# A paged-attention stage: added rotary scores read earlier, softmax steps on other pages, value products in two blocks

## The chip, the cores and the metric

The kernel runs on one core of a Trainium2 chip. The metric is the device time of one execution in microseconds; where several runs of a kernel are shown, their median counts.

## What is computed

One inference step of a two-layer decoder: an even layer (gated linear attention beside multi-head latent attention, MLA) and an odd layer (a gated recurrence), for a prompt of 1024 tokens and a sample group of 8 batches with 8 new tokens each. The change lies in the sample group's attention over its cached pages. Each batch has 32 pages of 128 tokens; a page holds 256 latent values and 32 unrotated rotary key values per token. Cut to what matters:

```python
def page_step(carry, p):
    phys = page_table[:, p]
    pos = p * PAGE_SIZE + jnp.arange(PAGE_SIZE)
    k, v = mla_keys(ckv_pool[layer, phys], kr_pool[layer, phys], pos, w_ukv, kh_norm)
    s = jnp.einsum('bqhd,bkhd->bhqk', q, k, preferred_element_type=F32)
    return update(carry, s, v), None          # running maximum, sum and weighted values

# mla_keys: keys of 8 heads (64 from the latents, 32 rotary ones shared by the heads),
# normalised over their 96 values, and the rotary part turned by the position
```

## The kernel before, in words

The program is a sequence of stages written engine by engine; within a stage each engine runs its own list in order, and semaphores tie the lists together. The stage of this case is the function `paged` (L1479 on). It starts near 700 us of the profiled span and ends near 1322 us.

It goes through 256 pages, 32 for each of 8 batches; four pages make a **group** (64 groups). The order of the work on each engine is that of its Python loop over the page number `p`. For one page:

- **SyncE** loads groups of pages (`load_group`, L1309): per page one DMA for the latents (128 KB) and one for the rotary keys (16 KB). The latents have room for 16 groups, so from the third batch on a group's load waits until the value products of the group 16 before it are done (`valued`).
- **GpSimd** squares a group's rotary keys (L1563) and turns them by their positions (`keys`, L1564 to L1570), two groups ahead.
- **TensorE**, loop at L1651: on a page with `p % 4 == 2` it first transposes a group's turned rotary keys (`turn_keys`, L1585 to L1589, into `pg_r`); then it transposes the page two ahead (`turn`, L1598), makes the page's keys and scores (`expand`, 12 products, L1618, into `pg_k`), and on `p % 4 == 2` the rotary scores of a group (`rope`, L1605, also into `pg_r`). Transposed keys and rotary scores lie in the same accumulator, so `turn_keys` waits until VectorE has read the rotary scores of the group before: `pe.wait_ge(rope_added, g - 1)`.
- **ScalarE** copies the transposed latents to a high part (`high`, L1678), squares the keys (L1685) and copies the scores (L1689).
- **VectorE**, loop at L1808: `low(p + 2)` (the low part of the latents, L1730), `sums(p)` (the sums of the squared keys, L1735), on `p % 4 == 0` `add_rope` (it adds the rotary scores to the scores of the group that has just ended, L1742, and tells it by `rope_added`), on `p % 4 == 3` `sum_keys` (L1748, which lets GpSimd go on).

When a batch has gone through its 32 pages, its **softmax steps** are spread over the pages of the next batch by the table `AT`. Its numbers say on which page after the end a step stands; page 0 is the first page of the next batch, and since 32 is a multiple of four, page 0, 4, 8, ... are those with `add_rope` and page 2, 6, 10, ... those with `turn_keys`. The steps on VectorE: `key` and `guess` (start of an inverse root), three `root` steps (L1764 to L1766 each), four `scale` (L1771), four `biggest` (L1778, L1783), `maximum` (L1791 to L1794), four `shift` (L1799), `add` (L1803). On TensorE: `turn` (a transposition of the maxima, L1638), `spread` (L1641), the products with the values (`values`, L1629, into `pg_o`; four blocks of two groups each), `fold` (L1647). On ScalarE: the exponential of the correction (L1695, on the page of `maximum`, where it waits for VectorE), four `exp` (L1699), `keep` (L1704). A step comes last in its page's list on each engine. The first batch has no ended batch beside it; seven batches have; the last batch's steps come with no pages beside them.

Behind the stage, `finish_even` and the odd layer follow unchanged.

Of the kernel before, what the change touches and what calls it, by code (L numbers as in the profile page):

```python
# [63 lines left out]
GP = 4  # L64
# [1414 lines left out]
def paged(c, d, WQ, qhl, QR, M, ACC, table, rotp, cp, kr, pages_in):  # L1479
# [3 lines left out]
    U = NPG // GP  # L1483
    NG = NB * U
    NPAGES = NG * GP
# [2 lines left out]
    MAGIC = 0x5F3759DF  # L1488
    WIDE = HM // 2 * NOPE
    Q4 = NPG // 4  # L1490
    AT = {"key": 1, "guess": 2, "root": (3, 4, 5), "scale": (6, 7, 8, 9), "biggest": (10, 11, 12, 13), "turn": 14,
          "maximum": 15, "spread": 17, "shift": (18, 19, 20, 21), "exp": (19, 20, 21, 22), "values": (24, 26, 28, 30),
          "keep": 31, "fold": 33, "add": 34}
    LAST = 35
    with ExitStack() as ctx:
        kg = c.sb(ctx, "kg", [P, GP, ROPE])
        ka = c.sb(ctx, "ka", [P, GP, ROPE])
# [16 lines left out]
        fold = c.sb(ctx, "fold", [P, HQ])  # L1514
# [23 lines left out]
        with nc.Block() as block:  # L1538
# [45 lines left out]
            def _(pe):  # L1584
# [37 lines left out]
                def values(b, s):  # L1622
                    g = U * b + s
                    if s == 0:
                        pe.wait_ge(prepared, 1)
                        pe.wait_ge(exped, 4 * b + 4)
                    for j in range(GP):
                        w = HALVES[j % 2]
                        mm = pe.matmul(po[w, 0:KVL + 1], s1[:, b % 2, s * GP + j, :], cp[:, g % R, j, :],  # L1629
                                       start=(s == 0 and j < 2), stop=(s == U - 1 and j >= 2))  # L1630
                    mm.then_inc(valued, 1)

                def after(b, l):
                    if l == AT["turn"]:
                        pe.wait_ge(mg_made, b + 1)
                        if b >= 1:
                            pe.wait_ge(added, b)
                        pe.transpose(po[0:HQ, 0:P], mg[:, 0, :], c.ident[:, :]).then_inc(max_turned, 1)  # L1638
                    if l == AT["spread"]:
                        pe.wait_ge(diag_made, b + 1)  # L1640
                        pe.matmul(po[:, P:P + HQ], c.ones[0:HQ, :], dg[:, :], start=True, stop=True).then_inc(spread, 1)  # L1641
                    if l in AT["values"]:
                        for s in range(2):
                            values(b, 2 * AT["values"].index(l) + s)
                    if l == AT["fold"]:
                        pe.wait_ge(values_kept, b + 1)
                        pe.matmul(po[0:HQ, 0:KVL + 1], fold[:, :], av[:, :], start=True, stop=True).then_inc(folded, 1)  # L1647
# [73 lines left out]
            def _(dve):  # L1721
# [15 lines left out]
                def add_rope(g):  # L1737
                    b, s = g // U, g % U
                    dve.wait_ge(roped, g + 1)
                    dve.wait_ge(scores_kept, GP * (g + 1))  # L1740
                    part = s1[:, b % 2, s * GP:(s + 1) * GP, :]
                    dve.tensor_tensor(part, part, prs[:, 0:GP * HQ].rearrange("p (g n) -> p g n", g=GP), ALU.add)\  # L1742
                       .then_inc(rope_added, 1)
# [62 lines left out]
                low(0)  # L1806
                low(1)
                for p in range(NPAGES + LAST):  # L1808
                    if p + 2 < NPAGES:
                        low(p + 2)  # L1810
                    if p < NPAGES:
                        sums(p)
                    if p % GP == 0 and GP <= p <= NPAGES:
                        add_rope(p // GP - 1)
                    if p < NPAGES and p % GP == 3:
                        sum_keys(p // GP)
                    for b, l in ended(p):
                        after(b, l)
# [769 lines left out]
```

## Time and profile before

| | us |
|---|---|
| median of 3 runs | 1898.48 (1895.51 to 1901.16) |
| the profiled execution's own time | 1899.87 |
| its span, first to last instruction | 1897.9 |
| TensorE matmul busy | 1724.8 (91%) |
| VectorE busy | 1003.9 (53%) |
| ScalarE busy | 764.6 (40%) |
| GpSimd busy | 388.0 (20%) |
| mean granted TensorE clock | 0.958 |

Busy times are shares of the span of one execution. The time of an execution is a little longer than the span. The page's engine shares are means over stages with different limits; what the change is worth is read from the stage between 700 and 1322 us alone.

### The profile page before, as it was taken

To read this page: it belongs to the slowest core of one execution; us is meant where nothing else is said; L and a number is where in the kernel's file an instruction comes from. 1 tells how busy PE (TensorE), PEld (TensorE's weight loads), DVE (VectorE), ACT (ScalarE), POOL (GpSimd) and SP (SyncE) were. 2 spreads that over 40 slices of the span, in tenths; PEclk is the share of its full clock that TensorE was granted. 3 is DMA by queue.
4 is the path that set the end of the run, shared out by engine and by line. 5 is a ranking of instruction groups with operands and counts; after the bars stand their busy time and mean duration, and the time that the engine had idled before them with its cause. 6 is when DMAs were issued, how large, how long until landed. Compare 5 with 4: busy or idle time off the path is not lost. (4 is left out here: it accounts for less than half of the span.)

```text
span 1897.9 us, 31055 instructions
## 1 busy us (share of the span) xinstructions
PE 1724.8 (91%) x10727; PEld 1458.8 (77%) x10727; DVE 1003.9 (53%) x1881; ACT 764.6 (40%) x1618; POOL 388.0 (20%) x596
## 2 busy tenths in 40 slices
PE   6999898779799879999999999995997999999799
PEld 5897698545366649988889888883886898898587
DVE  3311610756566645757658667675425465657511
ACT  5313520425345415545445444452322555454100
POOL 1000000422211322322322222220102113224200
PEclk9999898889899979999999999997998999999899
DMA  5112122220100033122312222211521010103221
GB/s 180 51 53 69 46 80 94 85 84 13 71 1 1 1 88 89 48 55 54 86 51 60 77 54 73 67 36 34 172 84 47 25 50 25 50 25 120 87 67 56
DMA packets 127645, 118.96 MB, mean 63 GB/s; under 512 B 47489, under 2 KB 109778, under 8 KB 127122
## 3 DMA queue, kind: packets, MB, share of 16 engines
q1 hardware_dynamic: 122802, 109.61, 19.6%
q10 hardware_dynamic: 4704, 7.59, 1.1%
q8 instruction: 77, 1.26, 0.3%
q14 instruction: 62, 0.51, 0.1%
HBM read 98.23 MB, written 18.91 MB: 62 GB/s over the span
## 5 line engine op out<-in xcount | busy, mean ns | idle before, releaser
L1618 PE MATMUL pg_k<-keys_queries,latents_high 128*128 128x288 f32 x2048 | 375.8, 305 | 0.0
L1618 PEld LDWEIGHTS pg_k<-keys_queries,latents_high 128*128 128x128 f32 x2048 | 296.0, 189 | 0.4 <-issue 0.4
L1735 DVE TENSOR_REDUCE ss<-sq_p 128x8 f32<-128x512 f32 x256 | 174.8, 683 | 145.3 <-ACT sq_p L1685 144.8
L2199 PE MATMUL rg_z<-x_odd_high,rg_w_parts 128*128 128x364 f32 (+1 forms) x960 | 241.7, 331 | 8.5 <-DVE x_odd_low L213 8.5
L1685 ACT ACTIVATE sq_p<-pg_k 128x512 f32<-128x512 f32 x256 | 153.1, 598 | 230.6 <-PE pg_k L1618 222.2
L1618 PE MATMUL pg_k<-keys_queries,latents_low 128*128 128x288 f32 x1024 | 219.9, 296 | 0.0
L2199 PEld LDWEIGHTS rg_z<-x_odd_high,rg_w_parts 128*128 128x128 f32 x960 | 171.6, 189 | 10.7 <-issue 10.1
L1618 PEld LDWEIGHTS pg_k<-keys_queries,latents_low 128*128 128x128 f32 x1024 | 163.7, 188 | 0.0
L2199 PE MATMUL rg_z<-x_odd_low,rg_w_parts 128*128 128x364 f32 (+1 forms) x480 | 158.3, 330 | 0.0
L1730 DVE TENSOR_TENSOR latents_low<-pg_c,latents_high 128x256 fp32r<-128x256 f32 x256 | 107.8, 421 | 49.6 <-ACT latents_high L1678 45.7
L1678 ACT ACTIVATE latents_high<-pg_c 128x256 fp32r<-128x256 f32 x256 | 99.8, 390 | 60.6 <-PE pg_c L1598 60.3
L446 PE MATMUL pz<-w_even_high,x_even_high 128*128 128x512 f32 (+5 forms) x288 | 108.8, 378 | 10.8 <-DVE w_even_low L213 6.6
L1563 POOL TENSOR_TENSOR ksq<-kr 128x128 f32<-128x128 f32 x64 | 30.3, 473 | 393.5 <-DVE ssr L1748 253.3
L446 PE MATMUL pz<-w_even_low,x_even_high 128*128 128x512 f32 (+5 forms) x288 | 105.8, 367 | 0.0
L446 PE MATMUL pz<-w_even_high,x_even_low 128*128 128x512 f32 (+5 forms) x288 | 105.7, 367 | 0.0
L1598 PE MATMUL pg_c<-ident,cp 128*128 128x128 f32 x512 | 100.4, 278 | 3.0 <-PEq L1346 2.5
L213 DVE TENSOR_TENSOR w_even_low<-w_even,w_even_high 128x512 fp32r<-128x512 f32 (+2 forms) x40 | 24.5, 621 | 132.6 <-ACT w_even_high L208 132.3
L2214 PE MATMUL rg_z<-x_odd_high,rg_w_parts 128*128 128x512 f32 x288 | 83.4, 405 | 10.7 <-DVE x_odd_low L213 10.7
L2199 PEld LDWEIGHTS rg_z<-x_odd_low,rg_w_parts 128*128 128x128 f32 x480 | 90.9, 189 | 0.6
L1598 PEld LDWEIGHTS pg_c<-ident,cp 128*128 128x128 f32 x512 | 64.6, 141 | 19.3 <-issue 13.7
L1185 PE MATMUL att_s<-KT,QT 96*128 96x512 f32 (+3 forms) x192 | 76.9, 529 | 0.9 <-PEq L936 0.9
L2214 PEld LDWEIGHTS rg_z<-x_odd_high,rg_w_parts 128*128 128x128 f32 x288 | 55.4, 194 | 25.4 <-DVE x_odd_low L213 12.6
(384 smaller groups left out, 3261.6 us busy)
## 6 DMA issues: line engine op xcount, KB each, us to landing
cp<-in_cache_ckv SPq DMA_DIRECT2D x256, 128.0 KB, 2.0
w_even<-in_w_in_even SPq DMA_DIRECT2D x24, 256.0 KB, 2.6
wu<-in_w_in_odd SPq DMA_DIRECT2D x10, 512.0 KB, 4.0
wg<-in_w_in_odd SPq DMA_DIRECT2D x10, 512.0 KB, 5.0
kr<-in_cache_kr SPq DMA_DIRECT2D x256, 16.0 KB, 1.8
out_w<-in_w_out_even SPq DMA_DIRECT2D x8, 512.0 KB, 5.1
out_res<-in_x_p SPq DMA_DIRECT2D x8, 512.0 KB, 4.4
mid_x_mid<-out_y SPq DMA_DIRECT2D x8, 512.0 KB, 2.9
```

The lines of the kernel that those rows point to most:

```text
L213: return dve.tensor_tensor(low, whole, high.bitcast(F32), ALU.subtract)
L446: mm = pe.matmul(z[0:rows(i), 0, 0:n], x[:, k, cols(i)], w[:, m % PARTS, 0:n], start=(k == 0 and part == 0), stop=(k == KC - 1 and part == 2))
L1185: mm = pe.matmul(heads(n)[:, e, a:a + w], QT[:, h + e, cols(i)], KT[:, h + e, a:a + w], start=True, stop=True)
L1563: pool.tensor_tensor(ksq[:, g % KQ], kr[:, g % KR], kr[:, g % KR], ALU.mult)
L1598: mm = pe.transpose(pc[p % 2][:, k, :], cp[:, g % R, j, k * P:(k + 1) * P], c.ident[:, :])
L1618: mm = pe.matmul(pk[p % 2][:, a, 0:WIDE + HQ // 2], w[:, p % CS, k, :], WQ[:, b % 2, k, s, a, :], start=(m == 0 and k == 0), stop=(m == 2 ...
L1678: act.activation(ch[:, p % CS, :, :], pc[p % 2][:, :, :], ACT.Copy).then_inc(high_kept, 1)
L1685: act.activation(sq[:, p % 2, :, :].rearrange("p (a h) w -> p a (h w)", a=2), pk[p % 2][:, :, 0:WIDE], ACT.Square, scale=QKD ** -0.5).then ...
L1730: dve.tensor_tensor(cl[:, p % CS, :, :], pc[p % 2][:, :, :], ch[:, p % CS, :, :].bitcast(F32), ALU.subtract).then_inc(low_kept, 1)
L1735: dve.tensor_reduce(ss[:, p // NPG % 2, p % NPG, :], sq[:, p % 2, :, :], X, ALU.add).then_inc(summed, 1)
L2199: mm = pe.matmul(pz[z][:, j, 0:m], w[:, k, :], x[:, k, t0:t0 + m], start=(k == 0 and part == 0), stop=(k == KC - 1 and part == 2))
L2214: mm = pe.matmul(pz[t % 2][:, n, :], xs_[t % 2][:, k, :], v[q][:, n * 512:(n + 1) * 512], start=(q == 0 and p == 0), stop=(q == LAST and p ...
```

## The change

Three edits, all in `paged`:

1. On VectorE, `add_rope` moves from behind `low(p + 2)` and `sums(p)` to the start of its page's list.
2. The table `AT` puts steps on other pages: `key`, `guess` and the first two `root` steps one page earlier (the third stays on page 5, so none is on page 4), `turn`, `maximum`, `spread`, `shift` and `exp` one page later, `keep` one earlier. `scale`, `biggest`, `fold` and `add` stay.
3. The value products of a batch come in two blocks of four groups, on pages 25 and 29, in the place of four blocks of two groups on pages 24, 26, 28 and 30.

No instruction is added or removed, and no tile changes.

```diff
--- before.py
+++ after.py
@@ -1488,10 +1488,11 @@
     MAGIC = 0x5F3759DF
     WIDE = HM // 2 * NOPE
     Q4 = NPG // 4
-    AT = {"key": 1, "guess": 2, "root": (3, 4, 5), "scale": (6, 7, 8, 9), "biggest": (10, 11, 12, 13), "turn": 14,
-          "maximum": 15, "spread": 17, "shift": (18, 19, 20, 21), "exp": (19, 20, 21, 22), "values": (24, 26, 28, 30),
-          "keep": 31, "fold": 33, "add": 34}
+    AT = {"key": 0, "guess": 1, "root": (2, 3, 5), "scale": (6, 7, 8, 9), "biggest": (10, 11, 12, 13), "turn": 15,
+          "maximum": 16, "spread": 18, "shift": (19, 20, 21, 22), "exp": (20, 21, 22, 23), "values": (25, 29),
+          "keep": 30, "fold": 33, "add": 34}
     LAST = 35
+    RUN = U // len(AT["values"])
     with ExitStack() as ctx:
         kg = c.sb(ctx, "kg", [P, GP, ROPE])
         ka = c.sb(ctx, "ka", [P, GP, ROPE])
@@ -1640,8 +1641,8 @@
                         pe.wait_ge(diag_made, b + 1)
                         pe.matmul(po[:, P:P + HQ], c.ones[0:HQ, :], dg[:, :], start=True, stop=True).then_inc(spread, 1)
                     if l in AT["values"]:
-                        for s in range(2):
-                            values(b, 2 * AT["values"].index(l) + s)
+                        for s in range(RUN):
+                            values(b, RUN * AT["values"].index(l) + s)
                     if l == AT["fold"]:
                         pe.wait_ge(values_kept, b + 1)
                         pe.matmul(po[0:HQ, 0:KVL + 1], fold[:, :], av[:, :], start=True, stop=True).then_inc(folded, 1)
@@ -1806,12 +1807,12 @@
                 low(0)
                 low(1)
                 for p in range(NPAGES + LAST):
+                    if p % GP == 0 and GP <= p <= NPAGES:
+                        add_rope(p // GP - 1)
                     if p + 2 < NPAGES:
                         low(p + 2)
                     if p < NPAGES:
                         sums(p)
-                    if p % GP == 0 and GP <= p <= NPAGES:
-                        add_rope(p // GP - 1)
                     if p < NPAGES and p % GP == 3:
                         sum_keys(p // GP)
                     for b, l in ended(p):
```

What moves, on VectorE, pages 2 to 4 after the third end (L1730 is `low`, L1735 `sums`, L1803 `add`, L1760 and L1761 `guess`, L1748 `sum_keys`, L1764 to L1766 a `root` step, L1742 `add_rope`). Before:

```order
L1803 SCALAR_TENSOR_TENSOR ACC<-ACC,corr,pg_o 64x257
L1760 TENSOR_SCALAR rk_p<-ss 128x256
L1761 TENSOR_SCALAR rk_p<-rk_p 128x256
L1730 TENSOR_TENSOR latents_low<-pg_c,latents_high 128x256
L1735 TENSOR_REDUCE ss<-sq_p 128x8
L1748 TENSOR_REDUCE ssr<-ksq 128x4
L1764 TENSOR_TENSOR ra<-rk_p 128x256
L1765 SCALAR_TENSOR_TENSOR ra<-ra,ss 128x256
L1766 SCALAR_TENSOR_TENSOR rk_p<-ra,rk_p 128x256
L1730 TENSOR_TENSOR latents_low<-pg_c,latents_high 128x256
L1735 TENSOR_REDUCE ss<-sq_p 128x8
L1742 TENSOR_TENSOR s<-s,pg_r 128x256
```

With the change (its lines are one higher: L1731 is `low`, L1743 `add_rope`, L1765 to L1767 a `root` step):

```order
L1804 SCALAR_TENSOR_TENSOR ACC<-ACC,corr,pg_o 64x257
L1765 TENSOR_TENSOR ra<-rk_p 128x256
L1766 SCALAR_TENSOR_TENSOR ra<-ra,ss 128x256
L1767 SCALAR_TENSOR_TENSOR rk_p<-ra,rk_p 128x256
L1731 TENSOR_TENSOR latents_low<-pg_c,latents_high 128x256
L1736 TENSOR_REDUCE ss<-sq_p 128x8
L1749 TENSOR_REDUCE ssr<-ksq 128x4
L1765 TENSOR_TENSOR ra<-rk_p 128x256
L1766 SCALAR_TENSOR_TENSOR ra<-ra,ss 128x256
L1767 SCALAR_TENSOR_TENSOR rk_p<-ra,rk_p 128x256
L1743 TENSOR_TENSOR s<-s,pg_r 128x256
L1731 TENSOR_TENSOR latents_low<-pg_c,latents_high 128x256
```

Before, one `root` step, `low` and `sums` stand between `sum_keys` and `add_rope`; now one `root` step alone does, another stands on page 2 behind `add`, and `low` comes behind `add_rope`.

On TensorE, around the first value block of the first ended batch (L1629 the value products, L1589 `turn_keys`, L1598 `turn`, L1618 `expand`). Before, from the block of page 24 to page 26:

```order
L1629 MATMUL pg_o<-cp,s 64x257 x8
L1598 MATMUL pg_c<-ident,cp 128x128 x2
L1618 MATMUL pg_k<-keys_queries,latents_high 128x288 x4
L1618 MATMUL pg_k<-keys_queries,latents_low 128x288 x2
L1618 MATMUL pg_k<-keys_queries,latents_high 128x288 x4
L1618 MATMUL pg_k<-keys_queries,latents_low 128x288 x2
L1589 MATMUL pg_r<-ident,krr_p 128x128
L1598 MATMUL pg_c<-ident,cp 128x128 x2
```

With the change, pages 25 and 26 (L1619 `expand`, L1630 the value products, L1590 `turn_keys`, L1599 `turn`):

```order
L1619 MATMUL pg_k<-keys_queries,latents_high 128x288 x4
L1619 MATMUL pg_k<-keys_queries,latents_low 128x288 x2
L1619 MATMUL pg_k<-keys_queries,latents_high 128x288 x4
L1619 MATMUL pg_k<-keys_queries,latents_low 128x288 x2
L1630 MATMUL pg_o<-cp,s 64x257 x16
L1590 MATMUL pg_r<-ident,krr_p 128x128
L1599 MATMUL pg_c<-ident,cp 128x128 x2
```

Before, a block of eight products (two groups) stands ahead of page 25; now one of sixteen (four groups) stands behind page 25, right ahead of `turn_keys` of page 26. In the trace each of these products shows as two.

## Rows read from the trace of the kernel before

**Rows 1.** Windows view, stage after batch one: PE, PEld, DVE, ACT, POOL busy, clock

```profile
768.00:1293.00 525.00, 509.32 (x3781) 461.16 (x3779) 358.33 (x781) 256.07 (x767) 138.92 (x330) 1.00 0.23 59
```

**Rows 2.** Waits view, 700 to 1300 us: total, times, longest

```profile
PEld pg_r L1589 <- POOLq L1572: 13.9, 14, 1.1
PEld pg_r L1589 <- issue: 11.8, 35, 0.6
PEld pg_o L1629 <- issue: 6.9, 28, 0.3
PEld pg_o L1638 <- DVEq L1785: 3.0, 7, 0.4
```

**Rows 3.** Timeline of TensorE, first end, page 26: start us, length us

```profile
824.08 0.43 PE L1618 MATMUL pg_k<-keys_queries,latents_low 128*128 128x288 f32 x2
824.35 0.27 PE L1589 MATMUL pg_r<-ident,krr_p 128*128 128x128 f32 x1
824.60 0.77 PE L1618 MATMUL pg_k<-keys_queries,latents_high 128*128 128x288 f32 x4
```

**Rows 4.** Timeline of TensorE, first end, page 22

```profile
814.03 0.42 PE L1618 MATMUL pg_k<-keys_queries,latents_low 128*128 128x288 f32 x2
814.48 0.30 PE L1589 MATMUL pg_r<-ident,krr_p 128*128 128x128 f32 x1
814.77 0.78 PE L1618 MATMUL pg_k<-keys_queries,latents_high 128*128 128x288 f32 x4
```

**Rows 5.** Timeline of VectorE, pages around the third end

```profile
918.89 0.28 DVE L1748 TENSOR_REDUCE ssr<-ksq 128x4 f32<-128x128 f32 x1
919.09 0.41 DVE L1730 TENSOR_TENSOR latents_low<-pg_c,latents_high 128x256 fp32r<-128x256 f32 x1
...
920.71 0.41 DVE L1742 TENSOR_TENSOR s<-s,pg_r 128x256 f32<-128x256 f32 x1
```

**Rows 6.** Timeline of VectorE, third end, pages 2 to 4

```profile
924.56 0.69 DVE L1735 TENSOR_REDUCE ss<-sq_p 128x8 f32<-128x512 f32 x1 [0.95 <-ACT sq_p L1685]
925.16 0.47 DVE L1803 SCALAR_TENSOR_TENSOR ACC<-ACC,corr,pg_o 64x257 f32<-64x257 f32 x1
...
927.60 0.42 DVE L1764 TENSOR_TENSOR ra<-rk_p 128x256 f32<-128x256 f32 x1
...
929.19 0.42 DVE L1730 TENSOR_TENSOR latents_low<-pg_c,latents_high 128x256 fp32r<-128x256 f32 x1
...
930.12 0.41 DVE L1742 TENSOR_TENSOR s<-s,pg_r 128x256 f32<-128x256 f32 x1
930.45 0.42 DVE L1764 TENSOR_TENSOR ra<-rk_p 128x256 f32<-128x256 f32 x1
...
931.83 0.42 DVE L1730 TENSOR_TENSOR latents_low<-pg_c,latents_high 128x256 fp32r<-128x256 f32 x1
```

**Rows 7.** Timeline of TensorE, third end, page 6

```profile
930.68 0.30 PE L1589 MATMUL pg_r<-ident,krr_p 128*128 128x128 f32 x1 [0.94 <-POOLq L1572]
```

**Rows 8.** Timeline of TensorE, first end, pages 10 and 18

```profile
788.16 0.42 PE L1618 MATMUL pg_k<-keys_queries,latents_low 128*128 128x288 f32 x2
789.02 0.30 PE L1589 MATMUL pg_r<-ident,krr_p 128*128 128x128 f32 x1 [0.43 <-DVE s L1742]
...
806.45 0.30 PE L1589 MATMUL pg_r<-ident,krr_p 128*128 128x128 f32 x1 [0.71 <-DVE s L1742]
```

**Rows 9.** Timeline of ScalarE, first end, page 15

```profile
804.31 0.20 ACT L1695 ACTIVATE corr<-mt 64x1 f32<-64x1 f32 x1 [1.80 <-DVE mt L1793]
```

**Rows 10.** Timeline of TensorE, first end, page 24: a value block

```profile
820.59 1.96 PE L1629 MATMUL pg_o<-cp,s 128*64 128x257 f32 x16
822.48 0.44 PE L1598 MATMUL pg_c<-ident,cp 128*128 128x128 f32 x2
```

**Rows 11.** Timelines of GpSimd and TensorE, first end, pages 28 to 30

```profile
832.00 0.47 POOL L1570 TENSOR_TENSOR krr_p<-ka,kb 128x128 f32<-128x128 f32 x1
...
836.18 0.27 PE L1589 MATMUL pg_r<-ident,krr_p 128*128 128x128 f32 x1
```

## The prediction

> **What bounds the kernel now.** I read the windows view first. Between 768 and 1293 us, the seven batches that have an ended batch's softmax steps beside them, TensorE is busy for 509.3 of 525.0 us at a granted clock of 1.00; VectorE for 358, ScalarE for 256, GpSimd for 139 [rows 1]. So TensorE's own list sets this stage. Only idle time of TensorE can be won, or start-up time between its instructions.
>
> The waits view tells where it idles: nearly all at `turn_keys` (L1589), under three names, "POOLq" 14 times, "issue" 35 times, and VectorE's `add_rope` (L1742) [rows 2, 8]. I hold that it is one wait, for `rope_added`. On page 6 after the third end `add_rope` ends at 930.12 + 0.41 = 930.53 [rows 6], and `turn_keys` starts 0.15 later, at 930.68, though the profile names GpSimd [rows 7].
>
> The timeline gives the price. Behind a value block, where VectorE has caught up, the last keys of a page and the first of the next stand 824.60 - 824.08 = 0.52 us apart with `turn_keys` between them [rows 3]. On an ordinary page it is 814.77 - 814.03 = 0.74 [rows 4]. So **every group pays 0.22 us** for a late `add_rope`. On page 10 the start of `turn_keys` is 789.02 - 788.16 = 0.86 behind the last keys in the place of 0.27 [rows 3, 8]: 0.59, and 0.04 behind it, 0.63 in all. There the profile's bracket says 0.43, so a bracket plus 0.2 is the loss: 0.91 on page 18 [rows 8], 1.14 on page 6 [rows 7].
>
> **The change, part by part.** The sum is made against the profiled execution, 1899.87 us, 1.4 above the median of 1898.48; I take the saving off the median.
>
> *`add_rope` first.* On a quiet page it now follows `sum_keys` at 919.09, where `low` started, in the place of 920.71: 1.6 us earlier [rows 5]. `turn_keys` lacked 0.2, so the ordinary wait is gone. `low` is pushed back by 0.33, the step from `add_rope` to the next instruction [rows 6]; VectorE idled longer than that ahead of `sums` (0.95 in one such place [rows 6]), and the low part is wanted only two pages on, so I cost it at nothing; without that idle time it would cost up to 0.33 a group. Places: seven in the first batch (7 x 0.22 = 1.5), pages 13 and 21 of each end (0.44), page 1 of the first end (0.22; at later ends `fold` stands there and covers it). On page 9 `low` and `sums`, 930.12 - 929.19 = 0.93 [rows 6], no longer stand ahead of it; the stall lacked 0.59, so all 0.63 goes.
>
> *Maximum off page 15.* `maximum` stood ahead of the `add_rope` of page 16. It now comes behind it on page 16, and the 0.91 of page 18 goes. `spread` itself moves from page 17 to 18 and costs the same. `maximum` also holds ScalarE for 1.80 us [rows 9], now one page later, two pages ahead of the copy of the turned keys that `rope` on page 18 waits for. ScalarE is busy 256/525 = 49% [rows 1], so in two pages of 525/224 = 2.3 us on the mean it could win back 2.4, more than the 1.80. The cost lies between nothing and 0.9 (half of the hold); I take 0.15, near the lower end, since pages without a step are shorter than the mean. Net 0.76.
>
> *Root steps off page 4.* This is the tight place, worked in the times of the third end [rows 6]. `add` starts at 925.16, as before, and hands over 0.08 before its end, as `add_rope` does (930.53 against 930.45): at 925.55. The first `root` takes 931.83 - 930.45 = 1.38, to 926.93. `low` and `sums` take 0.93, to 927.86; `sum_keys` 919.09 - 918.89 = 0.20 [rows 5], to 928.06. The second `root` runs beside GpSimd, 929.19 - 927.60 = 1.59, to 929.65. `add_rope` is done 0.41 later, 930.06, and `turn_keys` can start at 930.21. Undisturbed it would start at 930.68 - 1.10 = 929.58 (the bracket's 0.94 and the 0.16 between 0.43 and 0.59 [rows 7, 8]): it still stalls 0.63. And `low`, now behind `add_rope`, ends at 930.40; TensorE's transposition after next waits for it until 930.55, some 0.2 more. So 0.8 stays of 1.14: **0.34 saved at each of six ends**. At the first end there is no `add` (0.39 less): about 0.45 stays, 0.7 saved. Bounds: all of 1.14 stays, or none of it.
>
> In this step the row says that GpSimd beside it costs a `root` 0.21 us (1.59 against 1.38). The Trainium skill, page "SBUF — State Buffer", section "SBUF: two separate sides", has a harsher rule: VectorE instructions with two SBUF inputs and GpSimd instructions take one pair of ports as an exclusive lock, and the later one waits for the whole of the other. By that rule alone the saving would be 12.5, as the third rival below works out; the row speaks against it, and the sum goes by the row.
>
> *The turned maxima.* `turn` waits on page 14 for the last `biggest`: 3.0 us in seven places at the weight load [rows 2]. A page later it should not wait. Between 0 and 0.4 each; I take the middle, 0.2, since a start-up of its own may stay.
>
> *Value blocks.* Sixteen shown products take 822.48 - 820.59 = 1.89 us [rows 10], and that stays. A block's start-up, 6.9/28 = 0.25 at the weight load, goes with each block saved [rows 2]. At `turn_keys` the same view names 11.8/35 = 0.34 [rows 2] where 0.22 is lost; by that share 0.25 is 0.16. Two blocks less save 0.32 an end (bounds 0 and 0.5). VectorE and ScalarE stand still for 3.9 us in the place of 2.0; they are ahead there, so this costs nothing.
>
> *The tail.* The last batch's steps, from 1293 us on, keep their order and have no pages beside them: nothing.
>
> **Sum.** Each end: 0.63 + 0.44 + 0.76 + 0.34 + 0.2 + 0.32 = 2.69. Six ends 16.1; the first one 2.69 + 0.22 + 0.36 = 3.3; the first batch 1.5. Together **20.9 us**, so 1898.5 - 20.9 = **1877.6 us**. With single terms off by some tenths, 17 to 25 saved.
>
> **Rivals.**
>
> *VectorE later than my ledger.* All of the 1.14 stays on page 6 (2.0 + 0.7 = 2.7 lost) and ScalarE's hold costs 0.5 more at seven ends (3.5): 14.7 saved, 1883.8. For it: two `root` steps and `add` now follow each other closely. Against: VectorE has 30% free in the stage [rows 1].
>
> *The named waits are real.* "issue" is start-up time of TensorE and "POOLq" is GpSimd [rows 2]. Then only what is named `add_rope` goes. 0.22 stays in 7 places of the first batch, in five of every end and one more, 43 x 0.22 = 9.5, and page 6 gives nothing (2.7): 8.7 saved, 1889.8. Against: the 0.15 us between 930.53 and 930.68.
>
> *Root steps held by GpSimd.* The three instructions of the `root` on page 3 each wait for a whole GpSimd instruction, 0.47 [rows 11]: 1.41 in the place of 0.21, 1.2 more at seven ends, 8.4: 12.5 saved, 1886.0.
>
> *My ledger is too strict.* Nothing stays on page 6 (6 x 0.8 + 0.45) and ScalarE's hold is free (1.0): 27.2 saved, 1871.3.
>
> *Pages arrive late: slower.* A group's load waits for value products of the group 16 before it. The first block moves from page 24 to 25. Before, GpSimd has the turned keys at 832.00 + 0.47 = 832.47, and `turn_keys` of page 30 wants them at 836.18: 3.7 us to spare [rows 11], 15.6 behind the block's start at 820.59 [rows 10]. With the change that stretch holds one block's products more (1.9) and one page less (2.3 on the mean): the spare stays. If loads land later by more than 3.7 us, each further microsecond is paid at six ends; from 7.2 us later on (3.7 + 20.9/6) the change is slower, at 8.5 us by 7.9, 1906.4. Against it: every load starts at most one page later, and SyncE then finds four groups free at once.
>
> **How the numbers follow.** A difference under 0.3%, 5.7 us, can't be told from none here. Forecast 0.68; VectorE later 0.12; named waits 0.07; root held 0.02; ledger too strict 0.07; late pages 0.04, half of it slower and half within 0.3%. Of the named waits 0.01 counts as no difference, since 8.7 lies near the limit. Faster 0.95, same 0.03, slower 0.02. The range takes the forecast, the later VectorE and the strict ledger, 1871 to 1885; the rest is left out.
>
> **What would show it.** Right: "issue" and "POOLq" at `turn_keys` nearly gone from the waits; the 0.74 of a quiet page at 0.52; on page 6 a wait of 0.5 to 0.8, named `add_rope` or GpSimd, with the transposition behind it held by `low`; a wait at `rope` on page 18 under 0.3; value blocks of 32 shown products in some 3.8 us; TensorE's idle time between 768 us and the stage's last page down from 15.7 to about 6. Wrong: 0.74 unchanged (named waits), a new wait at `turn` or `expand` for `low` on quiet pages, or `turn_keys` of page 30 waiting for GpSimd behind DMA.

## The result and the profile after

The changed kernel takes **1871.88 us** (median of 4 runs, 1868.09 to 1873.87) against 1898.28 (4 runs, 1895.51 to 1901.16) for the kernel before, measured with it: the ratio is 0.9848, 95% interval 0.9827 to 0.987. That is 26.4 us by the medians (whose own ratio, 0.9861, lies within the interval); the forecast was 20.9. By the ratio, 0.9848 x 1898.5 = 1869.6 us, just under the range given, 1871 to 1885. The sign came as forecast and so did most of the mechanism on the pages; the size did not.

The page of after, span and engine shares:

```profile
span 1868.2 us, 31034 instructions
PE 1712.4 (92%) x10727; PEld 1461.3 (78%) x10727; DVE 995.8 (53%) x1881; ACT 762.5 (41%) x1618; POOL 388.2 (21%) x596
```

The windows view of after, over the seven batches with an ended batch beside them (columns as in [rows 1], then DMA share and GB/s):

```profile
767.40:1269.80 502.40, 499.81 (x3781) 463.83 (x3780) 356.27 (x781) 253.75 (x767) 139.45 (x330) 1.00 0.24 61
```

Same instructions, same clock, 22.6 us shorter. TensorE's idle time fell from 15.7 [rows 1] to 2.6 us, where about 6 was forecast; its busy time fell by 9.5 as well. Part of a start-up lies inside the length that a row shows for matmuls (two value blocks of 1.96 [rows 10] against one of 3.69 below), and so does most of a short delay: on the quiet page before, the last keys' row ends at 814.03 + 0.42 = 814.45, only 0.03 ahead of `turn_keys` [rows 4], where 0.22 was lost. Idle time alone would have told little over half.

The waits view of after, 700 to 1300 us:

```profile
PEld pg_r L1590 <- issue: 11.1, 26, 0.7
PEld pg_o L1630 <- issue: 6.7, 21, 3.5
PE pg_r L1590 <- DVE s L1743: 2.3, 6, 0.5
```

"POOLq" at `turn_keys` [rows 2] is gone, though GpSimd's list is what it was. "issue" is hardly smaller in sum, 11.1 us against 11.8, in 26 places for 35, so this sign of the forecast did not come. The trace tells them apart by page: none is left on a quiet page; 19 of 0.39 us stand behind a value block or behind `fold`, and the seven of page 6 make up 3.8. The six behind `fold` were among the 35 before, as long as now: they never belonged to `add_rope`.

TensorE's timeline, first end, page 22 and then the second value block with the `turn_keys` behind it:

```profile
810.61 0.43 PE L1619 MATMUL pg_k<-keys_queries,latents_low 128*128 128x288 f32 x2
810.88 0.27 PE L1590 MATMUL pg_r<-ident,krr_p 128*128 128x128 f32 x1
810.99 0.38 PE L1599 MATMUL pg_c<-ident,cp 128*128 128x128 f32 x2
811.12 0.77 PE L1619 MATMUL pg_k<-keys_queries,latents_high 128*128 128x288 f32 x4
...
830.29 3.69 PE L1630 MATMUL pg_o<-cp,s 128*64 128x257 f32 x32
833.92 0.33 PE L1590 MATMUL pg_r<-ident,krr_p 128*128 128x128 f32 x1
```

The quiet page now reads 811.12 - 810.61 = 0.51, where 0.74 stood [rows 4].

The tight place, third end, VectorE from page 2 to page 4 in after:

```profile
917.35 0.69 DVE L1736 TENSOR_REDUCE ss<-sq_p 128x8 f32<-128x512 f32 x1 [0.95 <-ACT sq_p L1686]
...
920.83 0.41 DVE L1765 TENSOR_TENSOR ra<-rk_p 128x256 f32<-128x256 f32 x1
921.28 0.51 DVE L1766 SCALAR_TENSOR_TENSOR ra<-ra,ss 128x256 f32<-128x256 f32 x1
921.82 0.57 DVE L1767 SCALAR_TENSOR_TENSOR rk_p<-ra,rk_p 128x256 f32<-128x256 f32 x1
922.43 0.42 DVE L1743 TENSOR_TENSOR s<-s,pg_r 128x256 f32<-128x256 f32 x1
922.76 0.42 DVE L1731 TENSOR_TENSOR latents_low<-pg_c,latents_high 128x256 fp32r<-128x256 f32 x1
```

And TensorE there, page 6:

```profile
922.99 0.30 PE L1590 MATMUL pg_r<-ident,krr_p 128*128 128x128 f32 x1 [0.46 <-DVE s L1743]
923.33 0.41 PE L1599 MATMUL pg_c<-ident,cp 128*128 128x128 f32 x2
```

From `sums` to `add_rope` it is 922.43 - 917.35 = 5.08 us; the ledger had 929.65 - 924.56 = 5.09 [rows 6]. `turn_keys` starts 922.99 - (922.43 + 0.42) = 0.14 behind it, and the transposition 0.15 behind the end of `low` (922.76 + 0.42): both steps as written.

Where the time went, from the profiled spans (1897.9 and 1868.2), cut at the stage's first and last key product (L1618 before, L1619 after), at the odd layer's first projection product and at the first product of its output weights:

| | before | after | saved |
|---|---|---|---|
| up to the stage | 702.2 | 702.9 | -0.8 |
| pages of the stage | 590.6 | 566.8 | **23.7** |
| last steps, then `finish_even` | 161.8 | 160.4 | 1.4 |
| odd layer, to its output weights | 295.8 | 290.4 | **5.4** |
| rest | 147.6 | 147.7 | 0.0 |

The pages gave 2.8 more than the forecast. The 5.4 of the odd layer come from a place that the change does not touch. These two are what the experiments are about. The other two differences, -0.8 and 1.4, lie within what the later runs of either kernel and of its variants show there: 698.9 to 703.9 us up to the stage, 160.2 to 162.6 for the last steps and `finish_even`.

### The profile page after: what moved, and what is told of

It is laid out like the page before. It is cut to its first block and busy times, and to the rows that moved or that the text cites. A ratio compares the mean times of both kernels' runs of the same rounds, so it can differ in the third digit from the quotient of the medians.

```text
span 1868.2 us, 31034 instructions
## 1 busy us (share of the span) xinstructions
PE 1712.4 (92%) x10727; PEld 1461.3 (78%) x10727; DVE 995.8 (53%) x1881; ACT 762.5 (41%) x1618; POOL 388.2 (21%) x596
## 5 line engine op out<-in xcount | busy, mean ns | idle before, releaser
L1619 PE MATMUL pg_k<-keys_queries,latents_high 128*128 128x288 f32 x2048 | 376.1, 306 | 0.0
L1619 PEld LDWEIGHTS pg_k<-keys_queries,latents_high 128*128 128x128 f32 x2048 | 296.1, 189 | 0.5 <-issue 0.4
L1619 PE MATMUL pg_k<-keys_queries,latents_low 128*128 128x288 f32 x1024 | 220.1, 296 | 0.0
L1619 PEld LDWEIGHTS pg_k<-keys_queries,latents_low 128*128 128x128 f32 x1024 | 163.7, 188 | 0.0
L1731 DVE TENSOR_TENSOR latents_low<-pg_c,latents_high 128x256 fp32r<-128x256 f32 x256 | 107.5, 420 | 49.5 <-ACT latents_high L1679 45.4
L1599 PE MATMUL pg_c<-ident,cp 128*128 128x128 f32 x512 | 98.7, 275 | 1.5 <-PEq L1346 0.8
L2215 PE MATMUL rg_z<-x_odd_high,rg_w_parts 128*128 128x512 f32 x288 | 83.0, 405 | 11.1 <-DVE x_odd_low L213 11.1
L1599 PEld LDWEIGHTS pg_c<-ident,cp 128*128 128x128 f32 x512 | 67.8, 141 | 10.2 <-issue 2.8
L2215 PEld LDWEIGHTS rg_z<-x_odd_high,rg_w_parts 128*128 128x128 f32 x288 | 55.6, 194 | 25.2 <-DVE x_odd_low L213 12.2
```

The source lines that it names most:

```text
L1599: mm = pe.transpose(pc[p % 2][:, k, :], cp[:, g % R, j, k * P:(k + 1) * P], c.ident[:, :])
L1619: mm = pe.matmul(pk[p % 2][:, a, 0:WIDE + HQ // 2], w[:, p % CS, k, :], WQ[:, b % 2, k, s, a, :], start=(m == 0 and k == 0), stop=(m == 2 ...
L1731: dve.tensor_tensor(cl[:, p % CS, :, :], pc[p % 2][:, :, :], ch[:, p % CS, :, :].bitcast(F32), ALU.subtract).then_inc(low_kept, 1)
L2215: mm = pe.matmul(pz[t % 2][:, n, :], xs_[t % 2][:, k, :], v[q][:, n * 512:(n + 1) * 512], start=(q == 0 and p == 0), stop=(q == LAST and p ...
```

## The experiments

**Theory A**: only the pages gain; the odd layer's 5.4 are chance of the runs, from a clash there that has nothing to do with the change. **Rival B**: the change alters how the odd layer's weights arrive, and earns the 5.4. And on the pages: which part of the change is worth what, against the terms of the sum.

In the odd layer each block has three long convolution instructions on VectorE (`xc`, L2343), each with a short one behind it, and GpSimd casts a block's weights (L2155) as soon as they have landed. For `xc` TensorE waits 6.4 us in four places in the profile of before, two of them of about 2 us, and 1.6 us in two places after. Before, around one of the two blocks with a 2 us wait, VectorE and GpSimd:

```profile
1564.83 1.04 POOL L2155 CAST rg_w_parts<-wu 128x1024 fp32r<-128x1024 f32 x1 [20.68 <-DMA wx<-in_rg_w_x]
1564.84 2.11 DVE L2343 SCALAR_TENSOR_TENSOR xc<-up,rg_vecs,xc 128x1024 f32<-128x1024 f32 x1
...
1565.95 3.20 POOL L213 TENSOR_TENSOR rg_w_parts<-wu,rg_w_parts 128x1024 fp32r<-128x1024 f32 x1
...
1566.99 2.25 DVE L2343 SCALAR_TENSOR_TENSOR xc<-us,rg_vecs,xc 128x64 f32<-128x64 f32 x1
```

After, a block without one:

```profile
1540.66 1.28 DVE L2344 SCALAR_TENSOR_TENSOR xc<-up,rg_vecs,xc 128x1024 f32<-128x1024 f32 x1
1540.71 2.13 POOL L2156 CAST rg_w_parts<-wu 128x1024 fp32r<-128x1024 f32 x1 [20.68 <-DMA wx<-in_rg_w_x]
1541.98 0.94 DVE L2344 SCALAR_TENSOR_TENSOR xc<-us,rg_vecs,xc 128x64 f32<-128x64 f32 x1
```

The cast and the long `xc` start within 0.05 us of each other, and whichever is second is stretched: `xc` from 1.28 to 2.11, or the cast from 1.04 to 2.13. In the first case GpSimd's next instruction also overlaps the short `xc`, which then takes 2.25 in the place of 0.28: VectorE loses 0.83 + 1.97 = 2.80 us in all. In the second case the short `xc` takes 0.94, a loss of 0.66. Only in the first case does TensorE wait, some 2 us at `rg_g` (L2207).

### The parts of the change, one at a time

**e1_rope_first**: edit 1 alone.

```diff
+                    if p % GP == 0 and GP <= p <= NPAGES:
+                        add_rope(p // GP - 1)
                     if p + 2 < NPAGES:
                         low(p + 2)
                     if p < NPAGES:
                         sums(p)
-                    if p % GP == 0 and GP <= p <= NPAGES:
-                        add_rope(p // GP - 1)
```

> Edit 1 alone: add_rope at the start of its page's list, table and value blocks as before. In the two profiles the pages' stretch (first to last key product) went from 590.6 to 566.8 us. Theory (TensorE pays for a late add_rope at turn_keys in every group, whatever the wait is named): the quiet 0.74 us becomes 0.52, the stalls on pages 10 and 18 go, and the stretch falls by 16 to 20 us; on page 6 the stall shrinks but part of it moves on to the low part two pages later. Rival (the waits named issue and POOLq are real): only those named add_rope go, 8 us at most.

Measured: 1890.45 us (7 runs) against 1906.54 (22 runs), ratio 0.9926 [0.9899, 0.9953]. The pages take 576.9 us in the profile. Its waits view, 700 to 1300 us:

```profile
PEld pg_c L1598 <- issue: 12.7, 39, 0.4
PEld pg_o L1629 <- issue: 12.1, 39, 3.5
PEld pg_c L1598 <- DVE latents_low L1730: 4.8, 14, 0.5
PEld pg_r L1589 <- issue: 3.8, 13, 0.4
```

At `turn_keys` 13 short "issue" waits are left of 35 (six of them behind `fold`, as before), and no "POOLq": nearly all of both names stood for the late `add_rope`. But `low` is late in its place, at the transposition `turn` (L1598), for 0.5 us at each of the seven ends: on page 7, where VectorE comes out of three `root` steps in a row, on pages 3 to 5. `low` behind `add_rope` is free only where VectorE has the slack. I had expected 16 to 20 us for the pages; page 7 (3.4 us at the seven ends) and page 14, where `turn` waits 1.8 longer for the last `biggest`, are what is missing.

**e2_steps_moved**: the table alone, four value blocks kept.

```diff
-    AT = {"key": 1, "guess": 2, "root": (3, 4, 5), "scale": (6, 7, 8, 9), "biggest": (10, 11, 12, 13), "turn": 14,
-          "maximum": 15, "spread": 17, "shift": (18, 19, 20, 21), "exp": (19, 20, 21, 22), "values": (24, 26, 28, 30),
+    AT = {"key": 0, "guess": 1, "root": (2, 3, 5), "scale": (6, 7, 8, 9), "biggest": (10, 11, 12, 13), "turn": 15,
+          "maximum": 16, "spread": 18, "shift": (19, 20, 21, 22), "exp": (20, 21, 22, 23), "values": (24, 26, 28, 30),
```

> Edit 2 alone: softmax steps on the pages of the change, add_rope where it was, four value blocks on pages 24, 26, 28, 30 (keep on 31). Theory: quiet groups keep their 0.74; page 18 gains some 0.5 an end, page 14 some 0.2, page 6 loses up to 0.5 an end because two root steps now stand ahead of low, sums and add_rope: 0 to 4 us saved. Rival (the table is what brings the gain, the place of add_rope is second): 10 us or more.

Measured: 1900.57 (10 runs), ratio 0.9965 [0.9948, 0.9982]; pages 585.8 us. The steps alone do not cure page 6: with `add_rope` still behind `low` and `sums`, its page interval (the start of one page's key products to the next's) grows from 3.05 to 3.50 us at the six later ends.

**e3_two_blocks**: the value blocks alone.

```diff
-          "maximum": 15, "spread": 17, "shift": (18, 19, 20, 21), "exp": (19, 20, 21, 22), "values": (24, 26, 28, 30),
+          "maximum": 15, "spread": 17, "shift": (18, 19, 20, 21), "exp": (19, 20, 21, 22), "values": (25, 29),
...
```

(The lines left out are those of `RUN`, as in the change.)

> Edit 3 alone: value products in two blocks of four groups on pages 25 and 29. Theory by the changed kernel's trace: two blocks cost 7.54 us an end in the place of 8.12, so 7 x 0.58 = 4 us. Rival, as the prediction priced it (a start-up of 0.16 for each block saved): 2.2 us. Second rival: a longer block lets ScalarE and VectorE run dry and a wait appears behind it: nothing, or slower.

Measured: 1901.72 (10 runs), ratio 0.998 [0.9964, 0.9997]; pages 587.9 us.

**b2_before_again**: the kernel before once more, a single run.

> The kernel before, unchanged, looked at once more. Theory (what was won behind the paged stage, 605 to 598 us in the two profiles, is a meeting of GpSimd's cast with VectorE's convolution in the odd layer that comes or stays away with the landing time of a weight load, and has nothing to do with the change): the pages' stretch is 590.6 again within 0.5, but the part behind it differs by 2 us or more from 605, and the 2 us waits of TensorE for xc are at other blocks or fewer. Rival (the part behind goes with the kernel): 605 within 0.5, with the same two waits.

Measured: 1908.93 us; pages 591.9, 1.3 more than in the first profile, all of it in the stage's first two page intervals: they take 5.6 to 7.1 us together over all the profiles, whatever the kernel. Without these two the same kernel repeats to some tenths: 584.9 in both profiles of before. Against b2 the pages save 15.0 by e1, 6.1 by e2 and 3.9 by e3; without the first two intervals 14.3, 4.8 (up to 4 was expected) and 4.1, together 23.2.

The whole change saved 23.7 in the first pair (23.8 without them), so the parts add up nearly; but they are not independent of each other. The intervals of the seven ends show it. On page 18 e1 alone saves 5.6 us, as much as the whole change, and e2 alone 3.8: either edit takes that stall away. On page 6 e1 saves 5.0 and the whole change only 2.6: next to `add_rope` in its new place the moved `root` steps cost 2.4 there. What edit 2 buys beside e1 is page 7 (3.4), page 9 (1.0) and page 14 with page 15 (3.4), 5.3 net of that loss.

In the odd layer b2 took 302.3 us where the first profile of the same kernel had 295.8. Its waits view over that layer, and GpSimd and VectorE in one of its blocks:

```profile
PE rg_g L2207 <- DVE xc L2343: 10.1, 6, 2.1
```

```profile
1509.27 1.04 POOL L2155 CAST rg_w_parts<-wu 128x1024 fp32r<-128x1024 f32 x1 [40.88 <-DMA wx<-in_rg_w_x]
...
1509.29 2.09 DVE L2343 SCALAR_TENSOR_TENSOR xc<-up,rg_vecs,xc 128x1024 f32<-128x1024 f32 x1
```

The same kernel thus differs from itself by 6.5 us there: five waits of about 2 us in the place of two.

### The odd layer's clash taken away

**b3_cast_waits** and **a3_cast_waits**: before and after, each with GpSimd's cast held until VectorE has done the block's convolution.

```diff
                     split(1, 64 * i + 64, 4 * i)
+                    pool.wait_ge(conv, 2 * i + 2)
                     split(0, 64 * i + 64, 4 * i + 2)
+                    pool.wait_ge(conv, 2 * i + 3)
```

> The kernel before, with one wait added in the odd layer: GpSimd's cast of a block's weights (L2155) starts only when VectorE's convolution of the block beside it is done. Theory (the cast and the last long convolution instruction start within some 0.1 us of each other; if the cast is first, the convolution instruction takes 2.1 us in the place of 1.28 and TensorE waits 2 us for it; if it is second, the cast and the short instruction behind it are slow): no 2 us wait of TensorE for xc is left, and the odd part, 290 to 305 us in the six profiles so far, falls to 283 to 288, below the best of them. Rival (the waits come from the landing of the weights itself): the odd part stays between 290 and 305, with waits elsewhere. The paged stretch stays at 590 to 592.

> The changed kernel with the same wait in the odd layer. Theory: the odd part is that of the kernel before with the wait, within 1 us, the paged stretch 566 to 568, and the whole difference between the two is the paged stage's, 23 to 26 us. Rival (the change itself gains behind the paged stage): the difference is 28 us or more.

Measured: b3 1895.63 us (6 runs) and a3 1870.39 (4 runs), against 1906.68 for before (9 runs): ratios 0.9952 [0.9927, 0.9978] and 0.9821 [0.9794, 0.9848]. GpSimd and VectorE of a3, a block:

```profile
1541.41 1.28 DVE L2346 SCALAR_TENSOR_TENSOR xc<-up,rg_vecs,xc 128x1024 f32<-128x1024 f32 x1
1542.73 0.28 DVE L2346 SCALAR_TENSOR_TENSOR xc<-us,rg_vecs,xc 128x64 f32<-128x64 f32 x1
```

```profile
1543.18 1.04 POOL L2156 CAST rg_w_parts<-wu 128x1024 fp32r<-128x1024 f32 x1 [21.32 <-DVE xc L2346]
```

All three lengths are undisturbed, no 2 us wait is left in either, and the odd layer takes 289.50 us in b3 and 289.54 in a3. With the clash away the two kernels are equal there, so theory A holds and B falls: the change earns nothing of its own in the odd layer. I had expected shorter times for that part, below 288; it came to 0.9 under the best run so far, after's 290.4, in which no long `xc` was stretched but the casts and the short `xc` were. The pages save 592.5 - 568.3 = 24.2 between these two, the medians 25.2.

**a2_after_again**: the changed kernel once more, on another chip than b3 and a3.

> The changed kernel, unchanged, once more. Theory (the change is worth the 24 us of the paged stretch, and what came on top in the first comparison was the odd layer's chance): about 24 to 25 us less than the kernel before on the same chip, ratio 0.987, with an odd part anywhere between 290 and 305 us. Rival (the change gains behind the paged stage too): 28 us or more, with an odd part near 290 again.

Measured: 1881.75 us (4 runs, 1880.6 to 1882.59) against 1904.64 (9 runs), ratio 0.988 [0.9853, 0.9907]. That is 22.9 us less, where 24 to 25 was expected and the rival wanted 28 or more. The pages take 567.6, near the 566.8 of the first profile; the odd layer 302.6, with four waits of about 2 us in the place of none. So the profiled run of the first result had an odd layer without these waits, and this is the same kernel with them. Whether the change shifts how often the clash comes is not shown by one profile a run; that this pair differs by less than b3 and a3 do speaks against a gain.

### The prices on the pages

**c1_roots_1_2_4**: from after, the steps one page earlier still, so that no `root` stands between `sum_keys` of page 3 and the `add_rope` of page 4.

```diff
-    AT = {"key": 0, "guess": 1, "root": (2, 3, 5), "scale": (6, 7, 8, 9), "biggest": (10, 11, 12, 13), "turn": 15,
-          "maximum": 16, "spread": 18, "shift": (19, 20, 21, 22), "exp": (20, 21, 22, 23), "values": (25, 29),
+    AT = {"key": 0, "guess": 0, "root": (1, 2, 4), "scale": (5, 6, 7, 8), "biggest": (9, 10, 11, 12), "turn": 14,
+          "maximum": 15, "spread": 17, "shift": (18, 19, 20, 21), "exp": (19, 20, 21, 22), "values": (25, 29),
```

> The changed kernel with key and guess on page 0, the root steps on pages 1, 2 and 4, scale on 5 to 8, biggest on 9 to 12, turn on 14, maximum on 15, spread on 17, shift on 18 to 21, exp on 19 to 22; value blocks on 25 and 29, keep on 30. Theory (page 6 stalls because two root steps stand close ahead of the add_rope and the low part of page 4; rope on page 18 because ScalarE is held on page 16): pages 5 and 18 fall by 0.8 and 0.15 an end, the stretch from 566.8 to 560 to 562. Rival (VectorE is late by its whole load and the wait only moves): the stretch stays at 565 or more, with a new wait at the low part.

Measured: 1877.97 us (4 runs), ratio 0.9862 [0.9833, 0.9891]; pages 563.2, 3.7 less than after, where 560 to 562 was expected: page 6 gains 5.3 at the seven ends, but the interval before it loses 1.0 (not traced) and page 18 gains nothing. The median is nevertheless above a3's; in the profiled run the odd layer took 301.4, with four waits. VectorE of c1, third end:

```profile
918.40 0.28 DVE L1749 TENSOR_REDUCE ssr<-ksq 128x4 f32<-128x128 f32 x1
918.59 0.41 DVE L1743 TENSOR_TENSOR s<-s,pg_r 128x256 f32<-128x256 f32 x1
```

`add_rope` follows `sum_keys` directly and is done at 919.00; `turn_keys` starts at 919.82 and waits for nothing. What had stayed of the stall on page 6 is gone: the interval is 1.92 at the six later ends, where it is 2.73 on the mean in after and 3.05 before.

**v1_one_block**: from after, one value block of eight groups.

```diff
-          "maximum": 16, "spread": 18, "shift": (19, 20, 21, 22), "exp": (20, 21, 22, 23), "values": (25, 29),
+          "maximum": 16, "spread": 18, "shift": (19, 20, 21, 22), "exp": (20, 21, 22, 23), "values": (25,),
```

> The changed kernel with all value products of a batch in one block of eight groups on page 25. Theory (each block has a start-up of its own, 0.29 us by the two profiles: 8.12 us an end in four blocks, 7.54 in two): 7 x 0.29 = 2 us less, stretch 564.8. Rival (what was saved lies in the place of the block, right ahead of turn_keys, not in the number of blocks): the stretch stays within 0.5 of 566.8. Second rival: ScalarE and VectorE run dry over 7.5 us and TensorE waits behind the block.

A single run: 1884.2 us, with five waits in the odd layer (304.8); pages 566.4, only 0.4 less than after, because the first two page intervals took 7.1 us where after had 5.8; without them it is 1.8 less, where 2 was expected. TensorE of v1, first end:

```profile
818.70 0.43 PE L1619 MATMUL pg_k<-keys_queries,latents_low 128*128 128x288 f32 x2
819.05 7.16 PE L1630 MATMUL pg_o<-cp,s 128*64 128x257 f32 x64
826.15 0.33 PE L1590 MATMUL pg_r<-ident,krr_p 128*128 128x128 f32 x1
```

The two value pages, 25 and 29, together take 9.16 + 1.89 = 11.05 in the place of 5.69 + 5.65 = 11.34 (means of seven ends): a block costs 0.29 us. Four blocks against two differ by 0.61 an end (before and after; 0.59 in e3 against b2), again 0.3 a block. The number of blocks counts and not their place: with the first block on page 26 in the place of 25 (v2, below) these two pages take the same 7.9 us together. The forecast had 0.16.

**v2_late_blocks**: from after, the value blocks one page later. This puts the slower rival, pages that arrive late, to the test.

```diff
-          "maximum": 16, "spread": 18, "shift": (19, 20, 21, 22), "exp": (20, 21, 22, 23), "values": (25, 29),
-          "keep": 30, "fold": 33, "add": 34}
+          "maximum": 16, "spread": 18, "shift": (19, 20, 21, 22), "exp": (20, 21, 22, 23), "values": (26, 30),
+          "keep": 31, "fold": 33, "add": 34}
```

> The changed kernel with its value blocks one page later, on 26 and 30 (keep on 31). Theory of the prediction's slower rival: the loads that wait for the first block start one page later, and the second block no longer stands ahead of turn_keys of page 30, so its 2.7 to 3.7 us to spare become 2.23 + 3.77 = 6.0 less: turn_keys of page 30 waits 2.3 to 3.3 us for GpSimd at six ends, 14 to 20 us more in all, stretch 581 to 588. Rival (loads are hidden anyway): the stretch stays within 1 us of 567 to 568.

A single run: 1901.28 us; pages 585.7, 18.1 more than a2 on the same chip, all of it on pages 24 to 31. Its waits view of TensorE, 820 to 1300 us, and the timeline of TensorE and GpSimd on page 30 of the second end:

```profile
PE pg_r L1590 <- POOLq L1573: 15.3, 6, 3.0
```

```profile
907.82 0.33 PE L1590 MATMUL pg_r<-ident,krr_p 128*128 128x128 f32 x1 [2.38 <-POOLq L1573]
```

```profile
905.28 0.40 POOL L1564 TENSOR_TENSOR ksq<-kr 128x128 f32<-128x128 f32 x1 [18.69 <-DMA kr<-in_cache_kr]
...
907.26 0.45 POOL L1571 TENSOR_TENSOR krr_p<-ka,kb 128x128 f32<-128x128 f32 x1
```

So the rival's mechanism exists, at six ends as it said, only not in the change: here "POOLq" is really GpSimd, whose last turning of the keys ends at 907.71, 0.11 ahead of `turn_keys`, and GpSimd itself had waited for the page's DMA. In after the same spare is 2.75 to 3.74 us; at the first end `turn_keys` starts at 833.92 (above) and GpSimd is done at 830.45 + 0.46:

```profile
830.45 0.46 POOL L1571 TENSOR_TENSOR krr_p<-ka,kb 128x128 f32<-128x128 f32 x1
```

One page later and the second block behind the `turn_keys` instead of ahead of it take 1.8 + 3.8 = 5.6 away, and 2.2 to 3.0 are missing. By the page intervals the six waits cost 16.9 (the bracket leaves out 0.27 each); page 30 of one end lost another 1.2, which was not traced.

### Together

**f1_together**: c1's table with one value block, and the cast's wait in the odd layer.

```diff
-    AT = {"key": 0, "guess": 1, "root": (2, 3, 5), "scale": (6, 7, 8, 9), "biggest": (10, 11, 12, 13), "turn": 15,
-          "maximum": 16, "spread": 18, "shift": (19, 20, 21, 22), "exp": (20, 21, 22, 23), "values": (25, 29),
+    AT = {"key": 0, "guess": 0, "root": (1, 2, 4), "scale": (5, 6, 7, 8), "biggest": (9, 10, 11, 12), "turn": 14,
+          "maximum": 15, "spread": 17, "shift": (18, 19, 20, 21), "exp": (19, 20, 21, 22), "values": (25,),
...
+                    pool.wait_ge(conv, 2 * i + 2)
                     split(0, 64 * i + 64, 4 * i + 2)
+                    pool.wait_ge(conv, 2 * i + 3)
```

> The changed kernel with the root steps of c1, one value block on page 25 and the cast's wait in the odd layer. If the three parts add up: stretch 563.2 - 2.1 = 561, odd part 289.5, no 2 us wait there; against the kernel before on the same chip some 31 us from the stage and up to 13 from the odd layer, ratio 0.977 to 0.981. If they hinder each other: the stretch stays above 564.

Measured: **1864.97 us** (5 runs, 1863.55 to 1865.69) against 1904.64, ratio 0.9793 [0.977, 0.9815]: faster than both kernels, and 16.8 below a2's 1881.75 on the same chip. Pages 561.2, odd layer 289.8, as expected if the three parts add up. At the first end GpSimd's spare ahead of page 30 is down to 0.97 us (3.01 in after), so little is left of the margin that v2 overdrew.

## Why the forecast was too small

The terms, all seven ends, against the page intervals of the first two profiles:

| term | forecast | measured |
|---|---|---|
| first batch | 1.5 | 1.45 |
| page 1, first end | 0.22 | 0.2 |
| page 6 (six ends 0.34, first 0.7) | 2.7 | 2.6 |
| page 9 | 4.4 | 4.5 |
| pages 13 and 21 | 3.1 | 3.5 |
| turned maxima and page 18 | 6.7 | 7.2 |
| **value blocks** | **2.2** | **4.3** |
| outside the pages | **nothing** | **6 in this pair** |

- **`add_rope` first: right, and worth more than I gave it.** The seven quiet groups of the first batch gave 1.58 (the 1.45 of the table has the stage's start in it), the other quiet groups 0.25 each where 0.22 was forecast, and "issue" and "POOLq" at `turn_keys` did nearly all stand for it (e1). The rival of the named waits is out: it gave 8.7 in all, and e1 alone saved 14.3 on the pages.
- **`low` costs nothing: right for the change outside page 6, not in general.** e1 shows it late once an end; edit 2, which takes the `root` off page 4, is the cover.
- **Page 6: the number right**, the ledger to 0.01 us and each of its steps to 0.02. The bracket of 0.46, 0.66 with the 0.2 that a bracket leaves out, stayed where 0.63 was forecast; the transposition comes 923.33 - 922.99 = 0.34 behind it, 0.23 more than the undisturbed 810.99 - 810.88, where 0.2 was forecast. c1 shows that all of it hung on the one `root`. Ends differ, though (intervals 2.38 to 2.84), so the total of 2.6 is luck in part. And I booked the saving to the wrong edit: in e1, with the `root` steps where they were, page 6 takes 2.34, less than the 2.73 of the whole change. The place of `add_rope` saves there, and the moved steps give half of it back.
- **Page 18: two errors that cancel.** In after `rope` starts at 876.59, right behind the keys (second end), so ScalarE's hold cost nothing where I took 0.15. But the stall was not 0.91: in e1, where it is gone and `spread` still stands on page 17, that page interval is 2.43 in the place of 3.20, so it was 0.77; a bracket plus 0.2 was too much there. The net of 0.76 was luck, and not due to the moved `maximum` either, since e1 had it without. `spread` costs the same 0.51 on either page, as forecast. The strict ledger's half on ScalarE was right, its half on page 6 wrong.
- **`root` and GpSimd.** On page 3 beside GpSimd the second and third instructions of the `root` take 0.51 and 0.57 in the place of 0.43 and 0.42 on page 2 (before's 1.59 against 1.38 [rows 6]); the rival of the held root, 1.2 us an end, did not come.
- **Value blocks: the mis-sized term.** I scaled the bracketed 0.25 at the weight load down to 0.16 by the share that `turn_keys` lost of its own. v1 shows 0.29 a block, above even the bracket; taken whole, the bracket would have given 3.5.
- **"The tail ... nothing" is the step that failed.** It held for the last steps (32.5 us in both), but behind them, too, I let unchanged code stand for unchanged time, without a reason and without a term in the range. The odd layer takes 295.8 and 302.3 us in two profiles of before, 290.4 and 302.6 in two of after, as the cast comes a little ahead of or behind the third long convolution, by 0.24 us at most in seven of the ten blocks. The profiled run of before already held two of its waits, and that of after held none. Had the profile of before been read there, two waits of 2 us at `rg_g` under "DVE xc" would have shown a price that depends on a landing time; by the runs made since, the range should have reached some 5 us lower and 7 higher. The change itself is worth 23.7 to 24.2 us on the pages, 3 above the forecast and inside the 17 to 25 given; the rest of the 26.4 is luck, the odd layer's above all (5.4 of 6.0 in the profiled pair).

## What to carry to other kernels

Price a start-up between groups of matmuls by two timelines that differ in the number of groups, not by the bracket of a wait, and count the busy time that disappears with it. Before a difference of some tenths of a per cent is forecast or explained, look for places in the unchanged code where two engines start within some 0.2 us of each other and one of them follows a DMA: the same kernel can differ from itself there by more than one of the change's terms, and one added wait that fixes the order can be worth as much as the edits. A deadline that moves by a page can be priced beforehand from its spare (2.8 to 3.7 us here, 5.6 taken away, 2.2 to 3.0 paid).

## What was unexpected on the chip

A GpSimd cast and a VectorE instruction with two large operands shut each other out nearly whole: 0.83 us on `xc` (2.11 against 1.28), or 1.09 on the cast (2.13 against 1.04) with another 0.66 on the next short `xc` (0.94 against 0.28). Where `xc` pays first, the short one behind it loses 1.97 more (2.25 against 0.28) beside GpSimd's next instruction and ends at 1566.99 + 2.25 = 1569.24, 0.09 behind it (1565.95 + 3.20 = 1569.15).

The ten profiles without the added wait have 80 such meetings, eight in each, and they all say the same. In 35 `xc` pays and ends 1.07 to 1.08 us behind the cast's end; in 45 the cast pays and ends 0.90 behind the end of `xc`. These distances do not depend on the starts, though the cast starts from 0.20 us ahead of `xc` to 0.63 behind it. All but 0.20 of the 1.28 and 0.14 of the 1.04 thus comes only when the other is done. The turn lies where the cast's row starts 0.05 us behind that of `xc`: up to 0.048 the cast still goes first, from 0.050 on `xc` does.

Together these waits cost some 11 us in the median: b3 stands 11.1 below before on the same chip, and a3 11.4 below a2, which ran on another.

The Trainium skill, page "SBUF — State Buffer", section "SBUF: two separate sides", says that a VectorE operation with two SBUF inputs and a GpSimd operation that reads SBUF take a shared port pair as an exclusive lock, held for the whole instruction by whoever starts first. In the odd layer the traces agree, by the numbers above: the one that is late ends a fixed 1.08 or 0.90 us behind the other, at all 80 meetings. On page 3 of the stage the same pairing stretched a VectorE instruction by 0.08 and 0.15 us only, so there the rule, read as a whole instruction lost, was too harsh, as [rows 6] had said.

What stays open is why the landing of the odd layer's weights falls ahead of that instant in some runs and behind it in others. The four runs of a2 agree within 2 us, but the seven of e1, also on one chip, range from 1880.6 to 1897.5, so neither the chip nor the kernel alone decides it.
